# Sums of a unit in one PSUM bank; the second layer's gate 1, shift 2 and scale 2 rows made by TensorE in its mixers

### What is the reference?

```python
def trunk_layer(x, cond, lw, ...):
    mods = silu(cond) @ lw['w_ada'] + lw['b_ada']
    shift1, scale1, gate1, shift2, scale2, gate2 = jnp.split(mods, 6, axis=-1)
    h = rms_norm(x, lw['norm1_gain']) * (1 + scale1) + shift1
    ... # mixers: pooling, neighbourhood attention, gated linear attention
    x = x + gate1 * (concat(y_pool, y_na, y_la) @ lw['w_out'])
    h2 = rms_norm(x, lw['norm2_gain']) * (1 + scale2) + shift2
    hg, hu = split(h2 @ lw['w_ffn_in'], 2)
    x = x + gate2 * ((silu(hg) * hu) @ lw['w_ffn_out'])
```

### Which lines change?

The three SBUF tiles that held the sums S1, S2 and S4 are gone. Each sum is now written, over the one before it, into bank 1 of the PSUM tensor acc[0], and so is S3, which had been written over a raw weight. The bank that took the A12 product alternately with bank 0 is no longer free for that, so all A12 products use bank 0. The order on VectorE follows: a sum is made after the low part of the sum before it, where it had been made up to a unit ahead.

The second layer's gate 1, shift 2 and scale 2 (24 rows) are made by TensorE in that layer's mixers, by the code that the first layer uses, from weights in the same layout; their loads are now in the second layer's mixers, and its context keys, values and first bias are loaded later. VectorE makes the other 32 rows: 24 in the first feed-forward, 8 in the second. They have three weight buffers, where there were two.

```diff
@@ -163,10 +163,13 @@
                     return seen
 
 
+ROWS_OUT = ((1, 1, 1, 1, 1, 1, 1, 0), (0,) * KT, (0,) * KT)
+
+
 def late_rows():
 
     rows, at = [], {}
-    rest = list(range(GATE2, 2 * NMOD))
+    rest = [*range(GATE2, NMOD + GATE1), *range(NMOD + GATE2, 2 * NMOD)]
 
     def take(key, n):
         if n:
@@ -178,11 +181,11 @@
         for c, n in enumerate(CHUNK_UNITS):
             if c == 0:
                 for j in range(PLAIN):
-                    take((l, "plain", j), int(l == 0 and j >= 2))
+                    take((l, "plain", j), 0)
             for i in range(n):
-                take((l, "unit", FIRST_OF[c] + i), int(l == 0 or c == 0))
+                take((l, "unit", FIRST_OF[c] + i), int((l == 0 or c == 0) and FIRST_OF[c] + i > 0))
             for m in range(KT):
-                take((l, "out", c, m), ((2, 2 - m % 2, 0)[c] if l == 0 else 2 * int(c == 0 and m < 2)))
+                take((l, "out", c, m), (ROWS_OUT[c][m] if l == 0 else int(c == 0 and m < 5)))
     assert not rest
     return rows, at
 
@@ -409,11 +412,10 @@
 
 
         with ExitStack() as first:
-            mod_w = [sb(f"mod_w{p}", [P, D], F32, first) for p in range(2)]
+            mod_w = [sb(f"mod_w{p}", [P, D], F32, first) for p in range(MOD_SLOTS)]
             for n in ("b11", "t1", "t2", "b21"):
                 combo[n] = [sb(f"{n}_{part}", [P, HALF_K, HALF], F32R, first) for part in ("hi", "lo")]
             raw2 = [sb(f"w_unit{i}", [P, KT * P], F32, first) for i in range(2)]
-            w_sum = {n: sb(f"w_{n}", [P, BLOCK], F32, first) for n in ("S1", "S2", "S4")}
         qn, kn = sb("qn", [P, 2, T]), sb("kn", [P, 2, T])
         ev = sb("ev", [P, T])
         with ExitStack() as first:
@@ -542,8 +544,8 @@
 
         def weight(pair_, kind):
 
-            tile, first_ = {"A11": (0, 0), "A12": (0, BLOCK), "A21": (1, 0), "A22": (1, BLOCK), "S3": (1, 0)}.get(kind, (None, 0))
-            return w_sum[kind][:] if tile is None else unit_raw[pair_][tile][:, first_:first_ + BLOCK]
+            tile, first_ = {"A11": (0, 0), "A12": (0, BLOCK), "A21": (1, 0), "A22": (1, BLOCK)}.get(kind, (None, 0))
+            return acc[0][:, 1, :] if tile is None else unit_raw[pair_][tile][:, first_:first_ + BLOCK]
 
         def in_slot(parts, c, b):
 
@@ -553,8 +555,7 @@
         def bank_a(s_):
             return (bank["S"], bank["P"])[s_ % 2][:, 0:HALF]
 
-        def bank_b(s_):
-            return acc[0][:, s_ % 2, 0:HALF]
+        bank_b = acc[0][:, 0, 0:HALF]
 
         def bank_c(s_):
             return acc[1][:, s_ % 2, 0:HALF]
@@ -603,9 +604,13 @@
                 def load_pair(q):
 
                     if q >= 2:
-                        sp.wait_ge(gm_used, q - 1)
+                        sp.wait_ge(gm_used, l * NMADE // 2 + q - 1)
+                    elif l and q == 0:
+                        sp.wait_ge(free["O"], 1 + l * len(FILLS["O"]))
+                        sp.wait_ge(mod_used, 2 * (len(LATE_ROWS) - KT))
+                        sp.wait_ge(block_done, l * NBLOCK)
                     for r in (2 * q, 2 * q + 1):
-                        sp.dma_start(gm[r % GM_SLOTS][:], a["w_ada"][GATE1 + r]).then_inc(gm_in[r % GM_SLOTS], 16)
+                        sp.dma_start(gm[r % GM_SLOTS][:], a["w_ada"][l * NMOD + GATE1 + r]).then_inc(gm_in[r % GM_SLOTS], 16)
 
                 sp.wait_ge(free["X"], 1 + l * len(FILLS["X"]))
                 sp.dma_start(wgate[:], a["wgate"][l]).then_inc(layer_in, 16)
@@ -618,15 +623,10 @@
                                       ("inv_w", inv_w), ("state", state_in)):
                             sp.dma_start(to[:], a[m]).then_inc(late_in, 16)
                     for q in range(NMADE // 2):
-                        if l == 0 and t == (T_V if q < 2 else T_PAIR + 2 + product_at(PAIR_STEP[q - 2]) // MMS):
+                        if t == (T_V if q < 2 else T_PAIR + 2 + product_at(PAIR_STEP[q - 2]) // MMS):
                             load_pair(q)
-                    if t == (T_K if l else T_PAIR + 4):
-                        if l:
-                            sp.wait_ge(free["O"], 1 + l * len(FILLS["O"]))
-                            sp.wait_ge(mod_used, 2 * (len(LATE_ROWS) - KT))
-                            sp.wait_ge(block_done, l * NBLOCK)
-                        else:
-                            sp.wait_ge(gm_used, NMADE // 2)
+                    if t == T_PAIR + 4:
+                        sp.wait_ge(gm_used, (l + 1) * NMADE // 2)
                         sp.dma_start(ctx_k[:], a["ctx_k"][l]).then_inc(ctx_in, 16)
                         sp.dma_start(ctx_v[:], a["ctx_v"][l]).then_inc(ctx_in, 16)
                         load_bias(0)
@@ -652,9 +652,9 @@
 
                     first, n = ROWS_AT.get((l, *key), (0, 0))
                     for r in range(first, first + n):
-                        if r >= 2:
-                            sp.wait_ge(mod_used, 2 * (r - 1))
-                        sp.dma_start(mod_w[r % 2][:], a["w_ada"][LATE_ROWS[r]]).then_inc(mod_in[r % 2], 16)
+                        if r >= MOD_SLOTS:
+                            sp.wait_ge(mod_used, 2 * (r - MOD_SLOTS + 1))
+                        sp.dma_start(mod_w[r % MOD_SLOTS][:], a["w_ada"][LATE_ROWS[r]]).then_inc(mod_in[r % MOD_SLOTS], 16)
 
                 def load_unit(c, i):
 
@@ -1541,9 +1541,9 @@
                         if name[0] in ("qsum", "ksum", "gsum"):
                             square_mean(name)
                     for i, at in enumerate(TURN_STEP):
-                        if l == 0 and g == at:
+                        if g == at:
                             take("P", f"g2_{i}")
-                            add_bias(GATE1 + KT * i, KT, turned("P", KT)).then_inc(free["P"], 1)
+                            add_bias(l * NMOD + GATE1 + KT * i, KT, turned("P", KT)).then_inc(free["P"], 1)
                     for i in range(2):
                         if g == 52 + 3 * i:
 
@@ -1591,8 +1591,8 @@
                     first, n = ROWS_AT[l, *key]
                     dve.wait_ge(rows_made, l + 1)
                     for r in range(first, first + n):
-                        p, row = r % 2, LATE_ROWS[r]
-                        dve.wait_ge(mod_in[p], 16 * (r // 2 + 1))
+                        p, row = r % MOD_SLOTS, LATE_ROWS[r]
+                        dve.wait_ge(mod_in[p], 16 * (r // MOD_SLOTS + 1))
                         for s in range(2):
                             dve.wait_ge(mod_used, 2 * r + s)
                             dve.scalar_tensor_tensor(
@@ -1659,10 +1659,12 @@
                     dve.wait_ge(unit_in[pair_], 32 * pair_loads(l, c, i))
                     one, two_, op = {"S1": ("A21", "A22", ALU.add), "S2": ("S1", "A11", ALU.subtract),
                                      "S4": ("A12", "S2", ALU.subtract), "S3": ("A11", "A21", ALU.subtract)}[kind]
-                    if kind != "S3" and i:
-                        dve.wait_ge(sum_low, lows_made(l, c, i - 1, kind))
                     if kind != "S1":
-                        dve.wait_ge(unit_sums, sums_made(l, c, i, kind) - 1)
+                        dve.wait_ge(sum_low, lows_made(l, c, i, SUM_ORDER[SUM_ORDER.index(kind) - 1]))
+                    elif i:
+                        dve.wait_ge(sum_low, lows_made(l, c, i - 1, "S3"))
+                    else:
+                        dve.wait_ge(acc_free[0], 1 + acc_uses(l, OUT_AT[c]))
                     dve.tensor_tensor(weight(pair_, kind), weight(pair_, one), weight(pair_, two_), op).then_inc(unit_sums, 1)
 
                 def sum_block_low(c, i, kind):
@@ -1711,7 +1713,7 @@
                     u = FIRST_OF[c] + i
                     block_of(c, i, "A12")
                     dve.wait_ge(copy1_made, l * NUNIT + u + 1)
-                    dve.tensor_tensor(bank_b(u), bank_b(u), copy1[:], ALU.add).then_inc(c11_made, 1)
+                    dve.tensor_tensor(bank_b, bank_b, copy1[:], ALU.add).then_inc(c11_made, 1)
 
                 def take_c12(c, i):
 
@@ -1738,11 +1740,12 @@
                         combo_low("t1")
                         row_differences("t2")
                     if j == 3:
+                        weight_sum(0, 0, "S1")
                         combo_low("b21")
                         combo_low("t2")
+                        sum_block_low(0, 0, "S1")
+                        weight_sum(0, 0, "S2")
                         row_differences("t4")
-                        for kind in SUM_ORDER:
-                            weight_sum(0, 0, kind)
                     dve.wait_ge(tile_done[1], 1 + slot_uses(l, g + 1) + 1)
                     dve.wait_ge(hid_lo, 1 + l * NHID + j)
                     dve.tensor_tensor(two(tmp[:, 1, 0:T]), acc_all(1), two(rstd[:]), ALU.mult)
@@ -1760,12 +1763,12 @@
                     dve.wait_ge(hid_hi, l * NHID + j + 1)
                     dve.tensor_tensor(y_lo[:, j, :], tmp[:, 1, 0:T], y_hi[:, j, :].bitcast(F32),
                                       ALU.subtract).then_inc(hid_lo, 1)
```

(50 more changed lines are left out.)

### What does the profiler show before the change?

The page is one execution under the profiler, slowest core; times in us unless marked ns, Lnnn a source line. Parts: engine busy times, 40 slices in busy tenths (PEclk is TensorE's granted clock), DMA queues, the critical chain, the costliest instruction groups (busy, mean ns, idle before and its releaser), DMA issues.

```text
span 1613.7 us, 29752 instructions
## 1 busy us (share of the span) xinstructions
PE 1516.8 (94%) x11672; PEld 1446.7 (90%) x11672; DVE 1220.0 (76%) x2228; ACT 732.4 (45%) x1473; POOL 378.5 (23%) x210
## 2 busy tenths in 40 slices
PE   4989999899899799979999899999998999999999
PEld 3878898799799699979998888888998999999998
DVE  4665888778997999799977878796799756725751
ACT  4382655446441145215544946545454414523541
POOL 0000000064233323333361000002532332332332
PEclk8899999999899889999999999999999999999999
DMA  9246322122333433433223122211222331231222
GB/s 349 91 141 224 125 84 73 40 78 67 116 130 138 169 113 134 170 140 118 102 79 106 58 70 89 88 54 53 79 79 91 131 106 64 79 106 64 79 84 99
DMA packets 55900, 171.92 MB, mean 107 GB/s; under 512 B 6497, under 2 KB 15969, under 8 KB 55521
## 3 DMA queue, kind: packets, MB, share of 16 engines
q1 hardware_dynamic: 55776, 170.27, 30.3%
HBM read 166.44 MB, written 3.80 MB: 106 GB/s over the span
## 4 chain that ended last, share of the span: by engine, by line
PE 61%; DVE 26%; issue 6%; ACT 4%; DMA 2%; SPq 0%; DVEq 0%; ACTq 0%; PEldq 0%
PE acc L1901 22%; PE acc L1884 10%; DVE banks_OX L1598 9%; PE acc L2280 6%; PE acc L1866 5%; PE bank_S L2280 4%; PE bank_P L2280 4%; DVE w_S L1666 3%; DVE w_lo L1674 2%; PE banks_OX L2085 1%; PE bank_S L2053 1%; PE banks_OX L2151 1%; DVE x L1582 1%; PE bank_P L2070 1%; DMA w_gm<-in_w_ada 1%
## 5 line engine op out<-in xcount | busy, mean ns | idle before, releaser
L745 POOL TENSOR_TENSOR w_lo<-w_raw,w_hi 128x1024 fp32r<-128x1024 f32 (+1 forms) x77 | 196.2, 2549 | 877.6 <-ACT w_hi L825 877.6
L825 ACT ACTIVATE w_hi<-w_raw 128x1024 fp32r<-128x1024 f32 (+2 forms) x121 | 122.8, 1015 | 341.1 <-PE acc L1901 168.5
L1901 PE MATMUL acc<-y_hi,w_hi 128*128 128x320 f32 x808 | 185.6, 311 | 11.8 <-ACT w_hi L825 9.2
L1901 PE MATMUL acc<-y_lo,w_hi 128*128 128x320 f32 x808 | 184.8, 310 | 0.0
L1582 DVE SCALAR_TENSOR_TENSOR x<-acc,mods,x 128x320 f32<-128x320 f32 (+2 forms) x192 | 72.6, 434 | 144.0 <-PE acc L1901 117.0
L1884 PE MATMUL acc<-h_hi,w_hi 128*128 128x322 f32 (+1 forms) x512 | 164.2, 321 | 2.1 <-DVE w_lo L1287 1.9
L1598 DVE SCALAR_TENSOR_TENSOR banks_OX<-mod_w,cond_rows 128x1024 f32<-128x1024 f32 x112 | 161.5, 1442 | 4.1 <-DMA mod_w<-in_w_ada 0.7
L1884 PE MATMUL acc<-h_lo,w_hi 128*128 128x322 f32 (+1 forms) x512 | 161.0, 314 | 0.3 <-PE bank_P L1823 0.3
L1884 PE MATMUL acc<-h_hi,w_lo 128*128 128x322 f32 (+1 forms) x512 | 160.2, 313 | 0.0
L1901 PEld LDWEIGHTS acc<-y_hi,w_hi 128*128 128x128 f32 x808 | 135.6, 189 | 13.5 <-issue 5.8
L1901 PEld LDWEIGHTS acc<-y_lo,w_hi 128*128 128x128 f32 x808 | 135.9, 189 | 0.0
(11 more groups left out here) (343 smaller groups left out, 4085.6 us busy)
## 6 DMA issues: line engine op xcount, KB each, us to landing
w_raw<-in_w SPq DMA_DIRECT2D x86, 512.0 KB, 3.5
mod_w<-in_w_ada SPq DMA_DIRECT2D x56, 512.0 KB, 3.6
w_unit<-in_wu SPq DMA_DIRECT2D x40, 512.0 KB, 4.4
w_raw<-in_wu SPq DMA_DIRECT2D x32, 512.0 KB, 4.3
w_raw<-in_w SPq DMA_DIRECT2D x32, 448.0 KB, 3.3
w_gm<-in_w_ada SPq DMA_DIRECT2D x24, 512.0 KB, 5.9
bias<-in_bias SPq DMA_DIRECT2D x24, 384.0 KB, 4.1
w_ada<-in_w_ada SPq DMA_DIRECT2D x16, 512.0 KB, 13.7
```

The source lines that it names most:

```text
L745: pool.tensor_tensor(w_lo[p][:, 0:n], raw[p][:, 0:n], w_hi[p][:, 0:n].bitcast(F32), ALU.subtract).then_inc(lo_made[p], 1)
L825: act.activation(w_hi[p][:, 0:n], raw[p][:, 0:n], ACT.Copy).then_inc(hi_made[p], 1)
L1901: mm = pe.matmul(acc[p][:, half, 0:m.shape[-1]], w[:, k * P:(k + 1) * P], m, start=w is w_hi[p] and k == 0 and part is hi, stop=w is w_lo[ ...
```

### How long did it take before?

| | us |
|---|---|
| median of 3 runs | 1614.39 |
| profiled execution, its own time | 1615.49 |
| its span | 1613.7 |
| TensorE (PE) busy | 1516.8 (94%) |
| VectorE (DVE) busy | 1220.0 (76%) |
| ScalarE (ACT) busy | 732.4 (45%) |
| GpSimd (POOL) busy | 378.5 (23%) |
| modulation rows by VectorE (L1598), 112 operations for 56 rows | 161.5 |
| sums' low parts by VectorE (L1674) whose source is one of the three sum tiles in SBUF, 108 | 92.3 |

### What happened to the run time?

The edit saved 1.4% of the run time.

The changed kernel took 1591.82 us (median of 4 runs, 1590.62 to 1594.68) against 1613.9 us before: 0.9859 of the time, 95% interval 0.9839 to 0.988. It is faster by 22 us, where 13 were forecast; the time lies inside the stated range.

What follows compares the result with a forecast made beforehand. TensorE was taken to set the end almost everywhere, with VectorE as full in the first layer's feed-forward; 1614 less 31 there plus 18 in the second layer's mixers gave 1601 us, 1588 to 1614 in 8 cases of 10.

Steps and rivals of the forecast that it cites:

- the output stages of chunks 0 and 1: First layer's feed-forward: moving 24 rows off VectorE, nearly all from these stages, should make 23 of 37 us vanish.
- 18 us in the second layer's mixers: Price charged for TensorE making the rows there, from the first layer's 86.5 us against the second's 67.5.
- the units' term: First layer's feed-forward units: 0.8 us lost on each of 17, about 14 us, of which about 8 taken back.
- total gain of 31 us in the first feed-forward: First layer's feed-forward: 23 us from rows moved off VectorE plus about 8 us in the units.
- Its forecast: Units: sums in PSUM shorten sums and low parts with both operands in SBUF, though one bank chains them; about 8 us.
- slower ending that the prediction named: Both layers' 36 units: VectorE waits for ScalarE at four sums, each unit 1 us longer; 1637 us, slower by over 1%: 0.08.

Runs made afterwards that it cites:

- the kernels with the same mixers: Three kernels with the changed kernel's mixers: only the 24 rows moved, sums in one SBUF tile, two rows with a tile again; those mixers took 237.6, 237.2, 234.7 us.

### Why the time fell, and where the prediction was right and wrong

**The main cause.** The kernel is faster because VectorE no longer falls behind TensorE in the two output stages of the first layer's feed-forward that had to make up to two modulation rows a tile. With the 24 rows moved to TensorE and nothing else, the kernel took 1590.0 us, all of the gain (1613.9 to 1591.8 us for the whole change); with the sums moved to the bank and nothing else it took 1611.6 us; and with the whole change, but two rows put again with each tile of the first output stage, it took 1607.4 us, though VectorE's work was the same.

Before the change the stage looked like this on VectorE (start, us, instruction; two updates of x with the two rows, four operations, between them):

```profile
514.07 1.14 DVE L1582 SCALAR_TENSOR_TENSOR x<-acc,mods,x 128x320 f32<-128x320 f32 x3
515.12 1.22 DVE L1598 SCALAR_TENSOR_TENSOR banks_OX<-mod_w,cond_rows 128x1024 f32<-128x1024 f32 x1
...
517.83 3.27 DVE L1598 SCALAR_TENSOR_TENSOR banks_OX<-mod_w,cond_rows 128x1024 f32<-128x1024 f32 x1
...
522.78 1.14 DVE L1582 SCALAR_TENSOR_TENSOR x<-acc,mods,x 128x320 f32<-128x320 f32 x3
```

8.7 us from one tile's update to the next, with no idle time. One of the four operations took 3.27 us where the first took 1.22, while GpSimd made a low part:

```profile
517.61 2.40 POOL L745 TENSOR_TENSOR w_lo<-w_raw,w_hi 128x1024 fp32r<-128x1024 f32 x1 [3.67 <-ACT w_hi L825]
```

Without these 2 us the step would take about 6.7 us, an estimate from these lines (8.71 less 3.27 plus 1.22), which is less than TensorE needs for a tile, 7.04 us. So it is two rows a tile and this meeting with GpSimd together that put VectorE behind; no run took the meeting away. After the change the stage looks like this (the bracket is idle time and what ended it):

```profile
501.10 1.14 DVE L1582 SCALAR_TENSOR_TENSOR x<-acc,mods,x 128x320 f32<-128x320 f32 x3 [1.22 <-PE acc L1903]
502.15 1.22 DVE L1598 SCALAR_TENSOR_TENSOR banks_OX<-mod_w,cond_rows 128x1024 f32<-128x1024 f32 x1
503.29 0.14 DVE L1598 DVE_READ_ACCUMULATOR banks_OX<-mod_w,cond_rows 128x1 f32 x1
503.47 3.26 DVE L1598 SCALAR_TENSOR_TENSOR banks_OX<-mod_w,cond_rows 128x1024 f32<-128x1024 f32 x1
...
508.14 1.13 DVE L1582 SCALAR_TENSOR_TENSOR x<-acc,mods,x 128x320 f32<-128x320 f32 x3 [1.16 <-PE acc L1903]
```

7.04 us a tile, and VectorE waits for TensorE. The sign of who waits for whom has turned, and that is the gain: 1.7 us a tile, and the queue of work that VectorE carried into the next chunk's first units, where TensorE had waited 11.3 us for updates of x. VectorE's lateness also held up the weights of the output stage itself, which are loaded behind the rows in one queue (8.1 us of TensorE's waits); no run parts this path from the direct one.

The traces say where the time went. With the rows alone, the last seven tiles of the two output stages take TensorE 49.4 and 43.3 us where they took 56.8 and 49.7, together 13.7 us less. From TensorE's first matmul in the next chunk's units to VectorE's first addition in them it is 13.0 us, twice, where it was 26.3 and 19.4, together 19.6 us less; for the first of the two, before and with the rows alone:

```profile
553.08 0.31 PE L2280 MATMUL bank_S<-b_hi,w_hi 128*128 128x320 f32 x1
...
579.34 0.47 DVE L1685 TENSOR_TENSOR tmp<-copy,bank_S 128x320 f32<-128x320 f32 x1
```
```profile
541.09 0.31 PE L2282 MATMUL bank_S<-b_hi,w_hi 128*128 128x320 f32 x1
...
554.10 0.47 DVE L1687 TENSOR_TENSOR tmp<-copy,bank_S 128x320 f32<-128x320 f32 x1
```

These are 33.3 of the 33.7 us that the rows alone take off from the first output stage to the third. From the first addition of chunk 1 to its last nothing changed (73.9 and 73.6 us).

**What was right.** The prediction took VectorE in the first layer's feed-forward as the limit, named the output stages of chunks 0 and 1 as the place where the rows hurt, took 23 us of the gain from there, and charged 18 us in the second layer's mixers by holding the first layer's mixers against the second's. The mixers cost 19.2 us in the traces. Comparing two layers that do the same work, one with the rows and one without, gave this price without knowing what it is made of. The outcome that came, faster by over 1%, had been given a chance of 0.36, less than a time within 1% (0.56).

**The step that failed: the units.** The prediction read one unit as 13.1 us, the interval between two of VectorE's additions, took 0.8 us on each of 17 units as lost to VectorE, and gave 8 us of that back through the bank. The interval was the longest of its kind. Four units together took 51.46 us, 12.87 each; after the change 50.55, 12.64 each; with the rows alone 51.21. On TensorE, seven units took 86.6 us in the first layer with the rows alone and 84.6 in the second, so a unit with a row lost 0.3 us, not 0.8; the bank made it 0.2 (85.9 us). The 14 us put down to the units were in fact mostly the queue left by the output stages. So the output stages and the queue behind them were mis-sized: 23 us predicted, 33.7 measured with the rows alone (from chunk 0's output stage to chunk 2's 316.8 us became 283.1). And the units' term was 8 us predicted; in that stretch the whole change is not shorter than the rows alone (283.8 against 283.1). The total gain of 31 us in the first feed-forward came out as 35.8 (33.0 in this stretch and 2.8 ahead of it) because the two errors nearly cancel; that is luck.

**What was left out.** The second layer's feed-forward got 4.2 us shorter (2.5 up to chunk 0's output stage, 1.7 behind it); the prediction had nothing for it. With the rows alone it is 3.9 us up to the output stage. A row no longer stands with the first unit of either layer, and around the second layer's TensorE had waited 6.9 us for sums' low parts; with the rows alone it still waits 4.7 us there, so this is not the whole of it. Its first output stage, which had two rows with each of two tiles and now has one with each of five, got 1.4 us shorter (50.8 to 49.4 for seven tiles). No run isolates the rest.

**The bank.** Its forecast was half right: an operation with a PSUM operand is shorter where GpSimd is at work (0.697 us against 0.917 us in SBUF in the mean of four sums of one kind, 0.689 against 0.719 us for the low parts), and VectorE has 21 us less work in the stretch than with the rows alone (206.80 against 228.06 us). But this buys no time that could be measured. The serial order that one place forces eats it: with that one place in SBUF the kernel took 1611.0 us, 21 us more than with the rows alone, at 13.26 us a unit, and PSUM only brings this back to 12.64. The slower ending that the prediction named, VectorE waiting for ScalarE's high parts in a chain of sums, is thus real: in 28 sums' low parts in and around chunk 1's units it waits 6.9 us. What the bank gives a unit, the order takes back at the end of the chunk: with the whole change seven units are 0.7 us shorter on TensorE than with the rows alone (85.9 against 86.6 us), and from the last of them to the last seven output tiles it is 0.9 us longer (9.25 against 8.31), with a wait of 1.2 us for ScalarE. That is why the stretch is no shorter.

**What stays open.** Of the 19.2 us in the second layer's mixers, TensorE is busy for 15.4 more (208.51 to 223.95 us). Leaving out three quarters of the products took away 3.7 to 7.0 us by the traces, against the kernels with the same mixers (2.6 by the medians, whose ranges overlap); leaving out 20 of the 24 loads took away nothing clear of the 3.3 us by which those kernels differ there. So some 10 us or more are not told apart: the turns of the rows and TensorE's change between kinds of work are candidates that were not tried, nor were products and loads left out together.

### What carries over to other kernels?

Ask of each stage which engine needs longer for one step of it, and by how much, before asking how busy an engine is: nine rows in the wrong stage cost 15.6 us here, while 18 us less VectorE work left elsewhere gained 2.4 by the medians. A stage in which a helper is slower than the main engine also leaves a queue, which shows as waits in the next stage, so do not size the next stage by one interval read there; take several, or the whole stretch. A wait for a load can be a slow engine's too: look at what its queue had waited for. And when a scratch place is made single to save memory, the order it forces must be costed with the saving.

### What did the runs show of the hardware that was not expected?

A modulation-row operation on VectorE takes 1.22 us, and up to 3.26 us when GpSimd makes a low part at the same time. In the changed kernel GpSimd's timeline has

```profile
489.90 2.41 POOL L745 TENSOR_TENSOR w_lo<-w_raw,w_hi 128x1024 fp32r<-128x1024 f32 x1 [3.83 <-ACT w_hi L825]
...
502.23 3.41 POOL L745 TENSOR_TENSOR w_lo<-w_raw,w_hi 128x1024 fp32r<-128x1024 f32 x1 [3.70 <-ACT w_hi L825]
```

The second one ends at 505.64, and the VectorE operation that began at 503.47 ends at 506.73, 1.09 us later, about its time when alone. GpSimd's own operation, which began at 502.23 just after a VectorE operation had (502.15, 1.22 us), took 3.41 us. The one at 489.90, beside which VectorE ran only operations with one operand in PSUM, took 2.41. Each seems to stand still while the other runs. The Trainium skill, SBUF — State Buffer, section "Who interferes with whom", says that a VectorE instruction with two SBUF inputs contends with a GpSimd instruction that reads SBUF, and that one with at most one SBUF input, outside the two-port performance modes, does not. The trace agrees on both: in the changed kernel's units the sums and low parts that read an operand from PSUM took 0.689 to 0.700 us in the mean of each group, and in the kernel before the groups of sums with both operands in SBUF had means from 0.683 to 1.602 us, by when they met GpSimd. Over the whole changed kernel (shortest, median and longest, in ns), no low part of a sum in PSUM took over 0.694 us, though some ran beside GpSimd, while a sum whose operands both lie in SBUF reached 1.391:

```profile
L1676 DVE TENSOR_TENSOR w_lo<-acc,w_hi x144: 676/692/694, 427.3 to 1532.4; 128x512 fp32r<-128x512 f32 x144
```
```profile
L1668 DVE TENSOR_TENSOR acc<-w_unit x40: 700/700/1391, 440.8 to 1531.0; 128x512 f32<-128x512 f32 x40
```
